# Gate and up products of the FFNs in two matmuls per weight block instead of three

## The chip, the core and the metric

The kernel runs on one core of a Trainium2 chip. Five engines work beside each other, each through its own instructions in order: TensorE (PE; its weight loads are listed apart, as PEld), VectorE (DVE), ScalarE (ACT), GpSimd (POOL) and SyncE (SP, which here only starts DMAs). They wait for each other by semaphores. Matmuls write PSUM, which has 8 banks of 512 fp32 columns on 128 partitions. The metric is the device time of one execution in microseconds (us).

## The reference, cut to what matters

256 tokens (SEQ) of width 1024 go through two layers, each with an FFN, a mixer of three branches and a second FFN, and then through one block with attention and 32 experts. All of it is fp32. The change is in the four FFNs alone:

```
def rmsnorm(x, g, eps=EPS):
    xf = x.astype(jnp.float32)
    y = xf * lax.rsqrt(jnp.mean(xf * xf, axis=-1, keepdims=True) + eps)
    return (y * g.astype(jnp.float32)).astype(x.dtype)
def swiglu(h, w_gate, w_up, w_down):
    return (jax.nn.silu(h @ w_gate) * (h @ w_up)) @ w_down
...
    for l in range(DEPTH):
        x = x + 0.5 * swiglu(rmsnorm(x, g_ffn1[l]), w_ffn1_gate[l], w_ffn1_up[l], w_ffn1_down[l])
...
        x = x + 0.5 * swiglu(rmsnorm(x, g_ffn2[l]), w_ffn2_gate[l], w_ffn2_up[l], w_ffn2_down[l])
```

`w_gate` and `w_up` are 1024 x 2816, `w_down` is 2816 x 1024.

## The kernel before, in words

Activations lie with channels on partitions and the 256 tokens along columns. To keep fp32 precision with fp32r matmuls, each factor is split into a high part (rounded to fp32r) and a low part (the rest), and a product is the sum of three: weight high by input high, weight high by input low, weight low by input high. `products` issues these three matmuls of 256 columns; each comes with its own load of a 128 x 128 weight block. The input of an FFN is `hs`, with both parts of a 128-channel chunk side by side: `hs[:, c, 0, :]` high, `hs[:, c, 1, :]` low.

Weights come in units of 128 x 1024 (eight blocks), three units to a tile of the ring that SyncE fills. For every unit ScalarE writes the high part (`round_unit`, into one of four buffers `u_hi`) and VectorE the low part (`low_unit`, `u_lo`). `round_unit(k)` waits until TensorE has started unit k - 3 (`unit_started`, raised by the first matmul of a unit), so rounding runs three units ahead. TensorE waits for `unit_lo` ahead of each unit.

The 2816 hidden channels are 22 tiles of 128. Tile i has a gate unit, an up unit and a down unit. TensorE's order is gate 0, up 0, a small matmul over the squares (`sum_partitions`, for the norm), gate 1, up 1, down 0, and then a loop (4 tiles in a pass) of gate i, up i, down i - 1; after the loop comes down 21. Gate and up of a tile share one PSUM bank, `(i - 1) % 4`: 256 columns each. Banks 4 to 7 collect the down products.

The norm is applied late. At the start of an FFN ScalarE takes the root of the mean square (`root`), VectorE the reciprocal (`recip_std`, into `rstd`). Per tile, VectorE multiplies the bank with `rstd` (`scale_of`, one operation of 512 columns into `gu`), ScalarE applies Silu to the gate half (`silu_of`), and VectorE multiplies the halves, rounds the result and takes the rest (`act_of`, three operations of 256 columns; they give `acts`, high and low). Down i waits for `act_ready` of tile i, and a unit's wait is all that holds TensorE elsewhere in the loop. ScalarE and VectorE work strictly in the order in which their operations are written: in the code of a tile, roundings and low parts stand between the steps on `gu`.

Of the kernel before, what the change touches and what calls it, by code (L numbers as in the profile page):

```python
# [11 lines left out]
ALU = mybir.AluOpType  # L12
# [98 lines left out]
def build(nc, stream, experts, x_in, konst_in, cpad_in, layer_in, lam_in, cols_in, relb_in, onehot_in, konst1_in,  # L111
          konst2_in, bias_rows, out):
    with ExitStack() as ctx:
# [7 lines left out]
        def sem(name):  # L121
            return ctx.enter_context(nc.semaphore(name))
# [156 lines left out]
        SSUM, DOWN = 2, 4  # L279
        SECOND_OUT = (0, 1, 6, 7)  # L280
# [23 lines left out]
        gu_ready, gu_scaled, silu_ready, act_ready = sem("gu_ready"), sem("gu_scaled"), sem("silu_ready"), sem("act_ready")  # L304
        act_made, act_rounded = sem("act_made"), sem("act_rounded")
# [62 lines left out]
        def f_count(l, f, i, g=0):  # L368
            return l * (2 * FF_TILES) + g * 4 + (f * FF_TILES + i + 1)
# [183 lines left out]
        def _(a):  # L553
# [35 lines left out]
            def root(q, eps):  # L589
                a.wait_ge(ssum_ready, q + 1)  # L590
                nc.scalar.activation(std[:, 0:TOK], ps[:, SSUM, 0:TOK], ACT.Sqrt, bias=eps_col[eps],
                                     scale=1.0 / D).then_inc(std_ready, 1)

            def ffn(l, f):
                k0 = (FFN1, FFN2)[f]

                def silu_of(i, g=0):
                    s = (i - 1) % 4
                    a.wait_ge(gu_scaled, f_count(l, f, i, g))
                    nc.scalar.activation(gu[:, s, 0, :], gu[:, s, 0, :], ACT.Silu).then_inc(silu_ready, 1)  # L600

                round_x(l * 3 + 2 * f, (LP_FFN1, LP_FFN2)[f])
                if f == 1:
                    round_unit(l, k0 + 2)
                round_unit(l, k0 + 3)
                round_unit(l, k0 + 4)
                root(l * 3 + 2 * f, EPS1)
# [3 lines left out]
                silu_of(0)  # L611
                round_unit(l, k0 + 6)
                round_unit(l, k0 + 7)
                silu_of(1)
# [377 lines left out]
        def _(v):  # L992
# [57 lines left out]
            def ffn(l, f, gain):  # L1050
                k0 = (FFN1, FFN2)[f]

                def scale_of(i, g=0):
                    s = (i - 1) % 4
                    v.wait_ge(gu_ready, f_count(l, f, i, g))
                    nc.vector.tensor_tensor(gu[:, s, :, :], ps[:, s, :].rearrange("p (a b) -> p a b", b=TOK), by_token(2), ALU.mult).then_inc(gu_scaled, 1)

                def act_of(i, g=0):
                    s = (i - 1) % 4
                    v.wait_ge(silu_ready, f_count(l, f, i, g))  # L1060
                    nc.vector.tensor_tensor(gu[:, s, 1, :], gu[:, s, 0, :], gu[:, s, 1, :], ALU.mult).then_inc(act_made, 1)
                    v.wait_ge(act_made, f_count(l, f, i, g))
                    nc.vector.tensor_copy(acts[:, s, 0, :], gu[:, s, 1, :]).then_inc(act_rounded, 1)
                    v.wait_ge(act_rounded, f_count(l, f, i, g))
                    nc.vector.tensor_tensor(acts[:, s, 1, :], gu[:, s, 1, :], acts[:, s, 0, :].bitcast(F32), ALU.subtract).then_inc(act_ready, 1)  # L1065
# [6 lines left out]
                recip_std(l * 3 + 2 * f)  # L1072
                scale_of(0)
                low_unit(l, k0 + 5)
                act_of(0)
                low_unit(l, k0 + 6)
                scale_of(1)
                low_unit(l, k0 + 7)
                act_of(1)
# [566 lines left out]
        def _(pe):  # L1646
# [9 lines left out]
            def sum_partitions(q):  # L1656
                pe.wait_ge(sqsum_ready, q + 1)
                mm_(ps[:, SSUM, 0:TOK], ones, sqsum[:, :], start=True, stop=True).then_inc(ssum_ready, 1)
# [23 lines left out]

            def project_tok(l, k, c, bank0, widths, last, h_count=None):
# [17 lines left out]
            def ffn(l, f):  # L1701
                k0 = (FFN1, FFN2)[f]

                def up_gate(i, k, g=0):
                    bank = (i - 1) % 4
                    project(l, k, ps[:, bank, 0:TOK], hs, g, h_count=l * 12 + (8 * f + 1) if i == 0 else None)
                    project(l, k + 1, ps[:, bank, TOK:2 * TOK], hs, g).then_inc(gu_ready, 1)
# [13 lines left out]
                sum_partitions(l * 3 + 2 * f)  # L1721
# [761 lines left out]
```

## Time and profile before

| | |
|---|---|
| median of 3 runs | 2680.25 us (2679.39 to 2680.74) |
| span of the profiled execution, first to last instruction | 2678.4 us |
| PE busy | 2580.5 us, 96% |
| DVE busy | 1507.2 us, 56% |
| ACT busy | 899.9 us, 34% |
| mean granted TensorE clock | 0.984 of full speed |

The profiled execution's own device time is not listed apart; its span lies 1.0 to 2.3 us under the times of the three runs. In the profile a row of a timeline has the start, the duration, engine, line, operation, output and inputs, and in brackets how long the engine had been idle and what ended that. A matmul's duration reaches from its start to its modelled end, and the next one starts before that; what a matmul costs in a row of them is the distance between two starts.

### The profile page before, as it was taken

How to read it: one execution, taken by the hardware profiler on the slowest of the kernel's cores; microseconds unless marked ns; L12 is line 12 of the kernel's file. 1: busy time of each engine (PE TensorE's matmuls, PEld its weight loads, DVE VectorE, ACT ScalarE, POOL GpSimd, SP SyncE). 2: the span in 40 equal slices, each digit the busy share in tenths (PEclk: the TensorE clock that was granted, in tenths of full speed). 3: DMA queues.
4: the chain of work that ended last, by engine and by line, in shares of the span. 5: the costliest groups of instructions: out<-in, count | busy, mean ns of one | idle time of the engine just before them, and what ended most of it. 6: DMA issues, size and time to landing. Idle time of an engine off the chain costs nothing.

```text
span 2678.4 us, 47640 instructions
## 1 busy us (share of the span) xinstructions
PE 2580.5 (96%) x19446; PEld 2091.0 (78%) x19447; DVE 1507.2 (56%) x2697; ACT 899.9 (34%) x1400; POOL 36.6 (1%) x24
## 2 busy tenths in 40 slices
PE   7999999999999999999999988999999999999998
PEld 6999699999999969999988878955555555555554
DVE  5666666666766666666676776534434434434344
ACT  4344454443444445443454544411111111111111
POOL 0000000000000000000000110000000000000000
PEclk9999999999999989999999998999999999999999
DMA  9644544454444445544454224689999999999997
GB/s 267 235 180 165 205 179 181 166 188 176 166 178 185 165 191 221 189 164 175 180 188 165 95 101 162 267 333 426 430 430 430 430 430 430 430 430 430 430 430 299
DMA packets 70926, 704.62 MB, mean 263 GB/s; under 512 B 11063, under 2 KB 11319, under 8 KB 14343
## 3 DMA queue, kind: packets, MB, share of 16 engines
q1 hardware_dynamic: 65736, 695.11, 64.8%
q0 software_dynamic: 5088, 8.05, 1.4%
q8 instruction: 76, 1.25, 0.2%
q14 instruction: 26, 0.21, 0.0%
HBM read 699.43 MB, written 3.67 MB: 263 GB/s over the span
## 4 chain that ended last, share of the span: by engine, by line
PE 76%; DMA 13%; DVE 6%; ACT 3%; issue 1%; SPq 0%; DVEq 0%; ACTq 0%
PE ps L1662 15%; PE ps L1665 15%; PE ps L1666 15%; DMA slot<-in_experts 13%; PE ps L2175 9%; PE ps L2199 5%; PE ps L2155 5%; PE ps L2212 2%; DVE u_lo L1002 2%; PE ps L1693 1%; PE ps L1696 1%; PE ps L1697 1%; PE ps L2185 1%; ACT u_hi L562 1%; ACT hs L585 1%
## 5 line engine op out<-in xcount | busy, mean ns | idle before, releaser
L1002 DVE TENSOR_TENSOR u_lo<-ring,u_hi 128x1024 fp32r<-128x1024 f32 x500 | 615.7, 1237 | 446.8 <-ACT u_hi L562 444.0
L562 ACT ACTIVATE u_hi<-ring 128x1024 fp32r<-128x1024 f32 x498 | 524.1, 1057 | 684.7 <-PE ps L1662 640.1
L1662 PE MATMUL ps<-hs,u_hi 128*128 128x256 f32 x2408 | 693.8, 288 | 18.4 <-DVE hs L1028 17.3
L1665 PE MATMUL ps<-hs,u_hi 128*128 128x256 f32 x2408 | 686.8, 285 | 0.0
L1666 PE MATMUL ps<-hs,u_lo 128*128 128x256 f32 x2408 | 686.4, 285 | 0.0
L1662 PEld LDWEIGHTS ps<-hs,u_hi 128*128 128x128 f32 x2408 | 467.7, 194 | 30.1 <-issue 19.6
L1665 PEld LDWEIGHTS ps<-hs,u_hi 128*128 128x128 f32 x2408 | 468.0, 194 | 0.4
L1666 PEld LDWEIGHTS ps<-hs,u_lo 128*128 128x128 f32 x2408 | 467.5, 194 | 0.0
L2175 PE MATMUL ps<-slot,xg 128*64 128x256 f32 x4032 | 461.0, 380 | 6.2 <-DMA slot<-in_experts 6.2
L2175 PEld LDWEIGHTS ps<-slot,xg 128*64 128x64 f32 x4032 | 287.7, 137 | 211.7 <-issue 66.3
L2199 PE MATMUL ps<-slot,eact 128*64 128x512 f32 x1008 | 244.2, 605 | 0.0
L1662 PE MATMUL ps<-acts,u_hi 128*128 128x256 f32 x704 | 199.8, 284 | 3.1 <-DVE acts L1065 3.1
L1666 PE MATMUL ps<-acts,u_lo 128*128 128x256 f32 x704 | 199.4, 283 | 0.0
L1665 PE MATMUL ps<-acts,u_hi 128*128 128x256 f32 x704 | 199.4, 283 | 0.0
L1538 DVE SCALAR_TENSOR_TENSOR y_tok<-ps,wt,y_tok 128x512 f32<-128x512 f32 x128 | 90.1, 746 | 193.8 <-PE ps L2212 193.8
L942 ACT ACTIVATE hid_tok<-ps 128x256 f32<-128x256 f32 x128 | 49.0, 383 | 396.6 <-PE ps L2175 396.6
L1662 PEld LDWEIGHTS ps<-acts,u_hi 128*128 128x128 f32 x704 | 135.3, 192 | 3.9 <-DVE acts L1065 3.9
L2155 PEld LDWEIGHTS ps<-place,h_tok 128*128 128x128 f32 x1024 | 119.7, 196 | 23.6 <-issue 23.6
L1665 PEld LDWEIGHTS ps<-acts,u_hi 128*128 128x128 f32 x704 | 135.3, 192 | 0.0
L1666 PEld LDWEIGHTS ps<-acts,u_lo 128*128 128x128 f32 x704 | 135.3, 192 | 0.0
L946 ACT ACTIVATE sig<-glu 128x128 f32<-128x128 f32 x128 | 39.6, 310 | 283.0 <-DVE glu L1564 283.0
L2199 PEld LDWEIGHTS ps<-slot,eact 128*64 128x64 f32 x1008 | 61.3, 136 | 93.7 <-issue 92.8
(368 smaller groups left out, 3027.5 us busy)
## 6 DMA issues: line engine op xcount, KB each, us to landing
slot<-in_experts SPq DMA_DIRECT2D x248, 1536.0 KB, 18.8
ring<-in_stream SPq DMA_DIRECT2D x184, 1536.0 KB, 6.4
extra_in<-in_experts SPq DMA_DIRECT2D x4, 1024.0 KB, 11.8
slot<-in_experts SPq DMA_DIRECT2D x4, 1024.0 KB, 4.9
bias<-bias_rows POOLq DMA_DIRECT2D x2, 1280.0 KB, 11.4
konst<-in_konst POOLq DMA_DIRECT2D x1, 2272.0 KB, 14.5
extra_out<-in_experts SPq DMA_DIRECT2D x4, 512.0 KB, 9.3
slot<-in_experts SPq DMA_DIRECT2D x4, 512.0 KB, 15.1
```

Of the source, the lines that this page charges most:

```text
L562: nc.scalar.activation(u_hi[buffer_of(l, k)][:, :], raw_unit(l, k), ACT.Copy).then_inc(unit_hi, 1)
L942: nc.scalar.activation(hid_tok[:, j % 2, :], ps[:, j % 2, 0:2 * P], ACT.Copy).then_inc(htok_copied, 1)
L946: nc.scalar.activation(sig[:, j % 2, :, :], glu[:, j % 2, :, :], ACT.Sigmoid, scale=ALPHA).then_inc(esig_ready, 1)
L1002: nc.vector.tensor_tensor(u_lo[b][:, :], raw_unit(l, kk), u_hi[b][:, :].bitcast(F32), ALU.subtract).then_inc(unit_lo, 1)
L1538: nc.vector.scalar_tensor_tensor(out=ys, in0=ps[:, banks[half], :], scalar=wt[:, t, 0, bass.ds(e, 1)], in1=ys, op0=ALU.mult, op1=ALU.add). ...
L1662: mm = mm_(dst, hi, x_hi, start=first, stop=False, skip_group_check=True)
L1665: mm_(dst, hi, x_lo, start=False, stop=False, skip_group_check=True)
L1666: return mm_(dst, lo, x_hi, start=False, stop=last, skip_group_check=True)
L2155: mm = mm_(ps[:, 2, c * CAP:(c + 1) * CAP], h_tok[:, t, c * P:(c + 1) * P], place[:, t, 0:CAP], start=t == 0, stop=t == TT - 1)
L2175: mm = mm_(ps[h * CAP:(h + 1) * CAP, j % 2, 0:2 * P], xg[:, b, k * PAIRS + c, :], w[:, at:at + 2 * P], start=k == 0 and c == 0, stop=k == ...
L2199: mm = mm_(ps[h * CAP:(h + 1) * CAP, 4, :], eact[:, j % 2, k, :], w[:, h * 512:h * 512 + 512], start=j == 0 and k == 0, stop=j == PAIRS - ...
L2212: mm_(ps[:, banks[h], :], placeT[rows, b, t * P:(t + 1) * P], outd[rows, :], start=True, stop=True).then_inc(scat_ready, 1)
```

## The change

Gate and up products are made by a new function. For each weight block one matmul of 512 columns multiplies the high part with both parts of the input (they lie side by side in `hs`) into a whole bank, and a second one of 256 columns adds the low part times the input's high part to the bank's first half. The product is then the sum of the bank's two halves. Gate and up need a bank each: `2 * (i % 2)` and the next one, so that two tiles are in flight where there were four banks of one tile each. `sum_partitions` of an FFN moves from bank 2 to bank 7.

ScalarE copies the second half of each bank to `gu` (`move_gate`, `move_up`), VectorE adds the first half to it. The gate is then multiplied with `rstd` and goes through Silu; after it, the gate is multiplied with `rstd` once more (for the up half, which is no longer scaled itself), and with the up sum. The products of the down units and of the mixer are as before.

```
+            def project_wide(l, k, bank, src, g=0, h_count=None):
+                hi, lo = unit(l, k, g)
+                for c in range(DC):
...
+                    b = slice(c * P, (c + 1) * P)
+                    mm = mm_(ps[:, bank, :], hi[:, b], src[:, c, :, :], start=c == 0, stop=False, skip_group_check=True)
+                    if c == 0:
+                        mm.then_inc(unit_started, 1)
+                    mm = mm_(ps[:, bank, 0:TOK], lo[:, b], src[:, c, 0, :], start=False, stop=c == DC - 1, skip_group_check=True)
...
                 def up_gate(i, k, g=0):
-                    bank = (i - 1) % 4
-                    project(l, k, ps[:, bank, 0:TOK], hs, g, h_count=l * 12 + (8 * f + 1) if i == 0 else None)
-                    project(l, k + 1, ps[:, bank, TOK:2 * TOK], hs, g).then_inc(gu_ready, 1)
+                    bank = 2 * (i % 2)
+                    project_wide(l, k, bank, hs, g, h_count=l * 12 + (8 * f + 1) if i == 0 else None).then_inc(gate_ready, 1)
+                    project_wide(l, k + 1, bank + 1, hs, g).then_inc(up_ready, 1)
```

On ScalarE:

```
+                def move_gate(i, g=0):
+                    a.wait_ge(gate_ready, f_count(l, f, i, g))
+                    nc.scalar.activation(gu[:, (i - 1) % 4, 0, :], ps[:, 2 * (i % 2), TOK:2 * TOK], ACT.Copy).then_inc(gate_moved, 1)
+                def move_up(i, g=0):
+                    a.wait_ge(up_ready, f_count(l, f, i, g))
+                    nc.scalar.activation(gu[:, (i - 1) % 4, 1, :], ps[:, 2 * (i % 2) + 1, TOK:2 * TOK], ACT.Copy).then_inc(up_moved, 1)
...
                         round_unit(l, kg + 3, g)
+                        move_gate(2 + s, g)
                         round_unit(l, kg + 4, g)
+                        silu_of(2 + s, g)
+                        move_up(2 + s, g)
                         round_unit(l, kg + 5, g)
-                        silu_of(2 + s, g)
```

On VectorE:

```
-                def scale_of(i, g=0):
+                def gate_of(i, g=0):
                     s = (i - 1) % 4
-                    v.wait_ge(gu_ready, f_count(l, f, i, g))
-                    nc.vector.tensor_tensor(gu[:, s, :, :], ps[:, s, :].rearrange("p (a b) -> p a b", b=TOK), by_token(2), ALU.mult).then_inc(gu_scaled, 1)
+                    v.wait_ge(gate_moved, f_count(l, f, i, g))
+                    nc.vector.tensor_tensor(gu[:, s, 0, :], ps[:, 2 * (i % 2), 0:TOK], gu[:, s, 0, :], ALU.add).then_inc(act_made, 1)
+                    v.wait_ge(act_made, made(i, g, 1))
+                    if i == 0:
+                        recip_std(l * 3 + 2 * f)
+                    nc.vector.tensor_tensor(gu[:, s, 0, :], gu[:, s, 0, :], rstd[:, 0:TOK], ALU.mult).then_inc(gu_scaled, 1)
...
                     v.wait_ge(silu_ready, f_count(l, f, i, g))
+                    nc.vector.tensor_tensor(gu[:, s, 0, :], gu[:, s, 0, :], rstd[:, 0:TOK], ALU.mult).then_inc(act_made, 1)
+                    v.wait_ge(up_moved, f_count(l, f, i, g))
+                    nc.vector.tensor_tensor(gu[:, s, 1, :], ps[:, 2 * (i % 2) + 1, 0:TOK], gu[:, s, 1, :], ALU.add).then_inc(act_made, 1)
+                    v.wait_ge(act_made, made(i, g, 3))
                     nc.vector.tensor_tensor(gu[:, s, 1, :], gu[:, s, 0, :], gu[:, s, 1, :], ALU.mult).then_inc(act_made, 1)
...
                         low_unit(l, kg + 3, g)
+                        gate_of(2 + s, g)
                         low_unit(l, kg + 4, g)
-                        scale_of(2 + s, g)
+                        act_of(2 + s, g)
                         low_unit(l, kg + 5, g)
-                        act_of(2 + s, g)
```

What moves is seen best in the order of the operations at the start of the first FFN; `u_hi_63` to `u_hi_66` are the four weight buffers. ScalarE before, from the rounding of unit 3 to that of unit 6:

```order
L562 ACTIVATE u_hi_66<-ring 128x1024
L562 ACTIVATE u_hi_63<-ring 128x1024
L591 ACT_TABLE_LOAD
L591 ACTIVATE std<-ps,konst 128x256
L609 ACTIVATE both_weight<-both_weight 128x8
L562 ACTIVATE u_hi_64<-ring 128x1024
L600 ACT_TABLE_LOAD
L600 ACTIVATE gu<-gu 128x256
L562 ACTIVATE u_hi_65<-ring 128x1024
```

ScalarE now, in the same place (line numbers are those of the changed kernel):

```order
L564 ACTIVATE u_hi_66<-ring 128x1024
L601 ACTIVATE gu<-ps 128x256
L564 ACTIVATE u_hi_63<-ring 128x1024
L605 ACTIVATE gu<-ps 128x256
L593 ACT_TABLE_LOAD
L593 ACTIVATE std<-ps,konst 128x256
L621 ACTIVATE both_weight<-both_weight 128x8
L564 ACTIVATE u_hi_64<-ring 128x1024
L610 ACT_TABLE_LOAD
L610 ACTIVATE gu<-gu 128x256
L601 ACTIVATE gu<-ps 128x256
L564 ACTIVATE u_hi_65<-ring 128x1024
```

The table load for the root stood behind the rounding of unit 4; it now stands behind the copy of up 0 as well, which waits for the end of the up unit.

VectorE before, from the low part of unit 4 to that of unit 6, where the first tile's activations are made:

```order
L1002 TENSOR_TENSOR u_lo_67<-ring,u_hi_63 128x1024
L1006 RECIPROCAL rstd<-std 128x256
L1056 TENSOR_TENSOR gu<-ps,rstd 128x512
L1002 TENSOR_TENSOR u_lo_68<-ring,u_hi_64 128x1024
L1061 TENSOR_TENSOR gu<-gu 128x256
L1063 CAST acts<-gu 128x256
L1065 TENSOR_TENSOR acts<-gu,acts 128x256
L1002 TENSOR_TENSOR u_lo_69<-ring,u_hi_65 128x1024
```

VectorE now, in the same place:

```order
L1018 TENSOR_TENSOR u_lo_67<-ring,u_hi_63 128x1024
L1077 TENSOR_TENSOR gu<-ps,gu 128x256
L1022 RECIPROCAL rstd<-std 128x256
L1081 TENSOR_TENSOR gu<-gu,rstd 128x256
L1018 TENSOR_TENSOR u_lo_68<-ring,u_hi_64 128x1024
L1087 TENSOR_TENSOR gu<-gu,rstd 128x256
L1089 TENSOR_TENSOR gu<-ps,gu 128x256
L1091 TENSOR_TENSOR gu<-gu 128x256
L1093 CAST acts<-gu 128x256
L1095 TENSOR_TENSOR acts<-gu,acts 128x256
L1077 TENSOR_TENSOR gu<-ps,gu 128x256
```

One multiplication of 512 columns has become four operations of 256 columns, one of them ahead of the reciprocal, and the second tile's gate step has moved ahead of the low part of unit 6.

## Rows read from the trace of the kernel before

**Rows 1.** The page: busy time, and the chain that ended last, by engine

```profile
PE 2580.5 (96%) x19446; PEld 2091.0 (78%) x19447; DVE 1507.2 (56%) x2697; ACT 899.9 (34%) x1400; POOL 36.6 (1%) x24
PE 76%; DMA 13%; DVE 6%; ACT 3%; issue 1%; SPq 0%; DVEq 0%; ACTq 0%
```

**Rows 2.** Timeline, PE: first matmul of a gate unit, of the down unit

```profile
101.96 0.28 PE L1662 MATMUL ps<-hs,u_hi 128*128 128x256 f32 x1
...
107.72 0.28 PE L1662 MATMUL ps<-acts,u_hi 128*128 128x256 f32 x1
```

**Rows 3.** Timeline, PE: 512-column matmuls of the mixer's projection

```profile
264.54 0.40 PE L1693 MATMUL ps<-u_hi,hs 128*128 128x512 f32 x1
...
272.71 0.39 PE L1693 MATMUL ps<-u_hi,hs 128*128 128x512 f32 x1
```

**Rows 4.** Busy by stretch: length, engines (instructions), granted clock, DMA share, GB/s

```profile
39.00:214.00 175.00, 175.00 (x1460) 175.00 (x1460) 110.68 (x144) 71.00 (x82) 1.97 (x2) 1.00 0.62 214
500.00:502.00 2.00, 2.00 (x10) 1.96 (x10) 1.70 (x5) 2.00 (x5) 0.00 (x0) 0.50 0.00 0
```

**Rows 5.** Timeline, PE, in the second of those stretches

```profile
500.03 0.41 PE L1665 MATMUL ps<-hs,u_hi 128*128 128x256 f32 x1
...
500.88 0.42 PE L1666 MATMUL ps<-hs,u_lo 128*128 128x256 f32 x1
```

**Rows 6.** Timeline, DVE and PE: the last tile of the first FFN

```profile
211.60 0.69 DVE L1056 TENSOR_TENSOR gu<-ps,rstd 128x512 f32<-128x512 f32 x1 [0.44 <-PE ps L1666]
212.81 1.23 DVE L1002 TENSOR_TENSOR u_lo<-ring,u_hi 128x1024 fp32r<-128x1024 f32 x1 [0.52 <-ACT u_hi L562]
213.95 0.42 DVE L1061 TENSOR_TENSOR gu<-gu 128x256 f32<-128x256 f32 x1
214.16 0.28 PE L1666 MATMUL ps<-acts,u_lo 128*128 128x256 f32 x1
214.73 0.42 DVE L1065 TENSOR_TENSOR acts<-gu,acts 128x256 fp32r<-128x256 f32 x1
215.21 0.39 PE L1662 MATMUL ps<-acts,u_hi 128*128 128x256 f32 x1 [0.77 <-DVE acts L1065]
215.43 0.28 PE L1665 MATMUL ps<-acts,u_hi 128*128 128x256 f32 x1
```

**Rows 7.** Who waited for the tile acts: engine, line: us, times

```profile
  PE ps L1662: 3.1, 4
```

**Rows 8.** Timeline, ACT, DVE, PE: start of the third FFN

```profile
702.37 1.28 ACT L591 ACT_TABLE_LOAD   x1
703.84 0.59 PE L1658 MATMUL ps<-sqsum,konst 128*128 128x256 f32 x2
704.47 0.47 ACT L591 ACTIVATE std<-ps,konst 128x256 f32<-128x256 f32 x1 [0.82 <-PE ps L1658]
704.98 1.75 DVE L1006 RECIPROCAL rstd<-std 128x256 f32<-128x256 f32 x1 [0.17 <-ACT std L591]
709.29 0.43 DVE L1065 TENSOR_TENSOR acts<-gu,acts 128x256 fp32r<-128x256 f32 x1
710.02 0.28 PE L1662 MATMUL ps<-acts,u_hi 128*128 128x256 f32 x1
```

**Rows 9.** Timeline, ACT and PE: the root in the first and second FFN

```profile
32.31 0.70 PE L1658 MATMUL ps<-sqsum,konst 128*128 128x256 f32 x2 [0.21 <-DVE sqsum L1014]
33.05 0.47 ACT L591 ACTIVATE std<-ps,konst 128x256 f32<-128x256 f32 x1 [1.30 <-PE ps L1658]
507.48 0.70 PE L1658 MATMUL ps<-sqsum,konst 128*128 128x256 f32 x2 [1.11 <-DVE sqsum L1014]
508.22 0.47 ACT L591 ACTIVATE std<-ps,konst 128x256 f32<-128x256 f32 x1 [2.21 <-PE ps L1658]
```

**Rows 10.** Groups by line and shape: PSUM read by ACT, DVE; busy us, mean ns

```profile
L942 ACT ACTIVATE hid_tok<-ps 128x256 f32<-128x256 f32 x128 | 49.0, 383 | 396.6 <-PE ps L2175 396.6
L1347 DVE TENSOR_TENSOR oas<-ps,oas 128x256 fp32r<-128x256 f32 x8 | 3.4, 421 | 2.1 <-ACT oas L818 2.1
```

More of the change, by code:

```diff
@@ L279, in build @@
         SSUM, DOWN = 2, 4
+        FSUM = 7
         SECOND_OUT = (0, 1, 6, 7)
@@ L303, in build @@
         qk_taken, gates_scaled = sem("qk_taken"), sem("gates_scaled")
-        gu_ready, gu_scaled, silu_ready, act_ready = sem("gu_ready"), sem("gu_scaled"), sem("silu_ready"), sem("act_ready")
-        act_made, act_rounded = sem("act_made"), sem("act_rounded")
+        gate_ready, gate_moved, up_ready, up_moved = sem("gate_ready"), sem("gate_moved"), sem("up_ready"), sem("up_moved")
+        gu_scaled, silu_ready, act_ready = sem("gu_scaled"), sem("silu_ready"), sem("act_ready")
+        act_made = sem("act_made")
         down_done = sem("down_done")
@@ L587, in round_x, with root @@
                     nc.scalar.activation(sq[:, 2 * b:2 * b + 2, :], x[:, 2 * b:2 * b + 2, :], ACT.Square).then_inc(sq_ready, 1)
-            def root(q, eps):
+            def root(q, eps, bank=SSUM):
                 a.wait_ge(ssum_ready, q + 1)
-                nc.scalar.activation(std[:, 0:TOK], ps[:, SSUM, 0:TOK], ACT.Sqrt, bias=eps_col[eps],
+                nc.scalar.activation(std[:, 0:TOK], ps[:, bank, 0:TOK], ACT.Sqrt, bias=eps_col[eps],
                                      scale=1.0 / D).then_inc(std_ready, 1)
@@ L605, in ffn @@
                 round_unit(l, k0 + 3)
+                move_gate(0)
                 round_unit(l, k0 + 4)
-                root(l * 3 + 2 * f, EPS1)
+                move_up(0)
+                root(l * 3 + 2 * f, EPS1, FSUM)
                 if l == 0 and f == 0:
@@ L611, in ffn @@
                 silu_of(0)
+                move_gate(1)
                 round_unit(l, k0 + 6)
+                silu_of(1)
+                move_up(1)
                 round_unit(l, k0 + 7)
-                silu_of(1)
                 with a.Fori(0, (FF_TILES - 2) // 4) as g:
@@ L1060, in act_of @@
                     v.wait_ge(silu_ready, f_count(l, f, i, g))
+                    nc.vector.tensor_tensor(gu[:, s, 0, :], gu[:, s, 0, :], rstd[:, 0:TOK], ALU.mult).then_inc(act_made, 1)
+                    v.wait_ge(up_moved, f_count(l, f, i, g))
+                    nc.vector.tensor_tensor(gu[:, s, 1, :], ps[:, 2 * (i % 2) + 1, 0:TOK], gu[:, s, 1, :], ALU.add).then_inc(act_made, 1)
+                    v.wait_ge(act_made, made(i, g, 3))
                     nc.vector.tensor_tensor(gu[:, s, 1, :], gu[:, s, 0, :], gu[:, s, 1, :], ALU.mult).then_inc(act_made, 1)
-                    v.wait_ge(act_made, f_count(l, f, i, g))
-                    nc.vector.tensor_copy(acts[:, s, 0, :], gu[:, s, 1, :]).then_inc(act_rounded, 1)
-                    v.wait_ge(act_rounded, f_count(l, f, i, g))
+                    v.wait_ge(act_made, made(i, g, 4))
+                    nc.vector.tensor_copy(acts[:, s, 0, :], gu[:, s, 1, :]).then_inc(act_made, 1)
+                    v.wait_ge(act_made, made(i, g, 5))
                     nc.vector.tensor_tensor(acts[:, s, 1, :], gu[:, s, 1, :], acts[:, s, 0, :].bitcast(F32), ALU.subtract).then_inc(act_ready, 1)
@@ L1071, in ffn @@
                 low_unit(l, k0 + 4)
-                recip_std(l * 3 + 2 * f)
-                scale_of(0)
+                gate_of(0)
                 low_unit(l, k0 + 5)
                 act_of(0)
+                gate_of(1)
                 low_unit(l, k0 + 6)
-                scale_of(1)
+                act_of(1)
                 low_unit(l, k0 + 7)
-                act_of(1)
                 with v.Fori(0, (FF_TILES - 2) // 4) as g:
@@ L1654, in sums, with sum_partitions @@
                 mm.then_inc(ssum_ready, 1)
-            def sum_partitions(q):
+            def sum_partitions(q, bank=SSUM):
                 pe.wait_ge(sqsum_ready, q + 1)
-                mm_(ps[:, SSUM, 0:TOK], ones, sqsum[:, :], start=True, stop=True).then_inc(ssum_ready, 1)
+                mm_(ps[:, bank, 0:TOK], ones, sqsum[:, :], start=True, stop=True).then_inc(ssum_ready, 1)
             def products(dst, hi, lo, x_hi, x_lo, first, last, begin=False):
@@ L1680, in project @@
                     mm = products(dst, hi[:, b], lo[:, b], src[:, c, 0, :], src[:, c, 1, :], c == 0, c == n - 1, begin=c == 0)
+                return mm
+            def project_wide(l, k, bank, src, g=0, h_count=None):
+                hi, lo = unit(l, k, g)
+                for c in range(DC):
+                    if h_count is not None and c % 2 == 0:
+                        pe.wait_ge(h_ready, h_count + c // 2)
+                    b = slice(c * P, (c + 1) * P)
[3 more added lines that the diff above has]
+                    mm = mm_(ps[:, bank, 0:TOK], lo[:, b], src[:, c, 0, :], start=False, stop=c == DC - 1, skip_group_check=True)
                 return mm
@@ L1720, in ffn @@
                 up_gate(0, k0)
-                sum_partitions(l * 3 + 2 * f)
+                sum_partitions(l * 3 + 2 * f, FSUM)
                 up_gate(1, k0 + 2)
```

2 lines of the change are left out of this document (added).

## The prediction

> **What bounds the kernel now.** I read the page first, for who is busy and which engine the chain of work follows: TensorE is busy 96% of the span and holds 76% of the chain, VectorE 6%, ScalarE 3% [rows 1]. Then the busy time by stretch: in the 175 us of an FFN's loop TensorE is busy in all 175, VectorE in 110.7, ScalarE in 71.0, DMA engines 62%, at full clock [rows 4]. So the loops of the four FFNs are bound by TensorE's stream of matmuls, and the question is what a matmul costs in it. That is read from the starts in the timeline, not from the durations (0.28 us), which overlap. From the first matmul of a gate unit to the first of the next down unit lie 48 matmuls of 256 columns and 5.76 us: 120.0 ns each [rows 2]. Of these, 256 columns at 2.4 GHz are 106.7 ns, and about 13 are a fixed part. The kernel also has the wide form, fp32r and 512 columns, in the mixer's projection, each with its own weight load: 36 of them in 8.17 us, 226.9 ns each [rows 3], which is 213.3 and again about 13.6.
>
> Last I looked at both ends of an FFN, where the down unit waits for `acts`. TensorE waited four times for them [rows 7], at down 21 of each FFN: VectorE's low part of the next unit stands ahead of `act_of`, so `acts` come at 215.15, when down 20's last matmul had started at 214.16 [rows 6]. The next two should have started at 214.28 and 214.40 and started at 215.21 and 215.43: 1.03 us lost, 0.10 of it in restarting. At down 0 nothing is lost, but it is close: `acts` end at 709.72, down 0 starts at 710.02 [rows 8].
>
> **The change part by part.**
>
> *The matmuls.* A weight block now costs one matmul of 512 columns and one of 256 in place of three of 256. By the two pitches that is 226.9 + 120.0 = 346.9 ns for 360.0: 13.1 ns saved. The columns are the same 768; what goes is one fixed part. There is no row where 512 and 256 columns alternate. Below, the saving is bounded by the half clock: there 256 columns cost (500.88 - 500.03) / 4 = 0.2125 us [rows 5], that is 256 at 1.2 GHz with no fixed part, so nothing would be saved. Above, it is bounded by all three fixed parts going, 40 ns. I take 13.1, since both forms show the same fixed part at the clock of the loops, which is the full one [rows 4].
>
> A rule of the Trainium skill (TensorE: Matmul & The Clock Gate, Back-to-back issue gap) gives the distance between warm matmuls as N / 2.4 + 2.5 ns, by which the dropped matmul would save 2.5 ns. The rows differ: 120.0 and 226.9 ns, where the rule has 109.2 and 215.8.
>
> Blocks: 4 FFNs x 22 tiles x 2 units x 8 = 1408. Tiles 0 and 1 are taken with the start below; 20 tiles in each FFN are left, 1280 blocks: 1280 x 13.1 ns = **16.8 us saved**.
>
> *The loop's other engines.* VectorE loses 0.69 us a tile (the 512-column scaling, [rows 6]) and gains four operations of 256 columns at 0.42 (with a PSUM operand 0.421, [rows 10]): +0.99. Its share of a tile was 110.7 / 175 x 8.64 = 5.46 us [rows 4]; now 6.45 of a period of 16 x 0.3469 + 24 x 0.120 = 8.43. ScalarE gains two copies of 0.383 [rows 10]: 71.0 / 175 x 8.64 = 3.51 becomes 4.27. Both fit. What hides their steps is the order: down i comes after gate and up of i + 1. With T the start of up i, I step through the code with these durations (0.05 for a semaphore, 0.45 from one dependent VectorE step to the next, 1.13 between the start of a low part and the next operation). `move_gate` T + 0.25 to 0.65; add and multiply to 1.6; rounding to 1.65, Silu to 2.1; low part 1.7 to 2.85; the second multiplication by `rstd` 2.85; up ends at T + 2.95 and `move_up` at 3.4; up sum 3.4, product 3.9, rounding 4.3, rest 4.7 to 5.1. `acts` are ready at T + 5.15. Down i starts at T + 2.78 + 2.88 + 5.55 = T + 11.2, so there are 6 us of cover, and the operations cost nothing in the loop; without it each 0.1 us past the cover would cost 8 us over 80 tiles. The banks are free in time too: gate i + 2 follows down i, which waits for the last reading of tile i.
>
> *The end.* For tile 21 there is no next gate and up: down 21 could start at T + 2.78 + 2.88 = T + 5.66, and `acts` come at T + 5.15, since `act_of` now stands ahead of the low part that delayed it. The wait goes: 4 x 1.03 = **4.1 us saved**. What is late next: the two low parts behind `act_of`, of units that are needed only after the norm's new input, and the second of them is tied to the start of down 21 as before. The bounds are 0 (`acts` 0.5 us later than I step) and 4.1.
>
> *The start.* Here VectorE's and ScalarE's new work is on the path. `root` stands behind `move_up(0)`, which waits for the end of up 0, and the table load of 1.28 us [rows 8] stands behind that. Third FFN: up 0 ended as `sum_partitions` began, 703.84; some 8 blocks at full clock make it 0.11 earlier; with the last matmul's tail (0.16), a semaphore, the copy (0.38) and the table load the root starts at about 705.65, not 704.47: +1.2. First FFN: TensorE had stood idle 0.21 before 32.31 [rows 9], up 0 ends at 31.97, the root starts at 33.7 instead of 33.05: +0.65. Second: idle 1.11 before 507.48, so copy and load end near 508.0, before the sum is there: the root stays at 508.22 [rows 9]. The fourth has the same pattern as the second. From the root's start to down 0 it was 5.55 us (704.47 to 710.02); now the chain is 0.51 to the reciprocal, 1.79 for it, 0.35 the multiplication, 1.13 the low part of unit 5, then 0.35, 0.45, 0.45, 0.33, 0.43 for `act_of` and 0.05: 5.84. TensorE is ready earlier than that and waits: +0.29 in each, and 0.10 for restarting. Sum: 1.2 + 0.65 + 4 x 0.39 = **3.4 us lost**. The gain in tiles 0 and 1 disappears in this wait. The bounds are a gain of 4 x 32 x 0.0131 = 1.7 (no wait) and a loss of 6.
>
> *Nothing else.* `sum_partitions` in bank 7 is read before down 0 writes there. What follows an FFN hangs on its end; the DMA queue refills a ring tile every 8.4 us instead of 8.6, at 62% load before [rows 4]. All four FFNs lie on the chain one behind the other, so the expert stage, where transfers hold the chain, starts earlier by the same time.
>
> Sum: 16.8 + 4.1 - 3.4 = 17.5 us. The profiled span of 2678.4 becomes 2660.9; the runs lie 1.0 to 2.3 us above it, and the median of 2680.25 becomes **2662.8 us** (-0.65%).
>
> **The rivals.**
>
> *The fixed part does not go with the matmul* (5%). If the 13 ns belong to the turn from one product to the next, a 512-column matmul that carries two products keeps both, and a block stays at 360 ns. For it: the half clock shows no fixed part at all [rows 5], so it is not a plain cost of issue. Against it: 512 columns show 13.6, not 27 [rows 3]. Only the terms of end and start are left, -4.1 and +3.4: about 2679.5, no change.
>
> *A small share of it goes* (3%). The two pitches leave open what part of the 13 ns is the matmul's own and what part comes with the change of weights, which the third product still needs; if a fifth is its own, 2.6 ns, the blocks save 3.4 us: 2676, no change that can be told. Against it again: each matmul of either form has a weight load, and both show the whole 13. The rule of the Trainium skill quoted above is of this kind: its 2.5 ns give 3.2 us.
>
> *VectorE becomes the bound of the loop* (5%), the slower case. Place: `gate_of` waits for a copy that ScalarE can start only after a unit's end, and VectorE is in order, so all behind it waits. If each step of the other engines is exposed (the copies 0.38 + 0.38, Silu 0.40, a rounding 1.06, the tails of gate and up 0.3 each), the period is 6.45 + 2.8 = 9.3 us instead of 8.43: 80 x 0.84 = 67 us, 2730. It decides where the period passes 8.64, the one of before, and is worse than before from about 8.65 on. Against it: the 6 us of cover, and VectorE's 23% of idle time.
>
> *The ends turn out badly* (8%): the wait at down 21 stays and the start loses 6 us. 16.8 - 6 = 10.8, some 2669.5; still faster.
>
> **How the numbers follow.** The forecast has 79%; its own range is 2659 to 2667: the ends' bounds (up to 4 us), the start's (-3 to +5, not both at once), and about 1.5 for stretches at half clock after each idle time, whose length I can't foretell. Reaching to the bad ends, the range is 2658 to 2670. A measurement of this kernel can tell about 0.2%, 5.4 us, from no change. Faster by more: forecast and bad ends, 87%; within it: 8%; slower: 5%.
>
> **What would show it.** Starts 0.227 us apart after a 512-column matmul and 0.120 after a 256-column one, a down unit every 8.43 us, no idle time of TensorE inside the loops; no wait at down 21; a wait for `acts` at each down 0, of up to 1.5 us, longest in the third FFN, and there the root near 1.2 us later. It is wrong if the block keeps 360 ns, or if TensorE waits for `acts` inside a loop.

## The result: half of the forecast gain, and the profile after

The changed kernel takes 2671.32 us (median of 6 runs, 2670.09 to 2674.28), the one before 2679.82 in runs beside it (6, 2678.86 to 2680.74): a ratio of 0.997, with a 95% interval of 0.9959 to 0.998. It is faster by 8.5 us where 17.5 were forecast, and the time lies outside the range. The profiled execution has a span of 2669.0 us against 2678.4, so 9.4 us are to be found in the two traces.

First the page: busy time with the number of instructions, the chain by engine, and the two matmuls of a weight block, to be read beside [rows 1].

```profile
PE 2570.4 (96%) x18038; PEld 2013.9 (75%) x18039; DVE 1586.6 (59%) x2961; ACT 957.5 (36%) x1576; POOL 36.6 (1%) x24
...
PE 78%; DMA 12%; DVE 7%; ACT 3%; issue 1%; SPq 0%; DVEq 0%; ACTq 0%
...
L1719 PE MATMUL ps<-hs,u_hi 128*128 128x512 f32 x1408 | 508.2, 403 | 10.9 <-DVE hs L1044 10.9
...
L1722 PE MATMUL ps<-hs,u_lo 128*128 128x256 f32 x1408 | 397.8, 283 | 0.0
```

The 1408 wide matmuls (512 columns) and the 1408 low ones (256) are there, 1408 fewer in all, and TensorE still holds the chain. VectorE and ScalarE are busy longer; VectorE's share of the chain goes from 6% to 7%, ScalarE's stays at 3%. Next the busy time of the first FFN's loop and of the stretch at half clock (columns as in [rows 4]).

```profile
44.00:211.00 167.00, 167.00 (x1094) 152.22 (x1094) 124.99 (x197) 81.58 (x118) 1.97 (x2) 1.00 0.60 210
498.00:500.00 2.00, 1.95 (x7) 1.12 (x5) 1.86 (x5) 2.00 (x6) 0.00 (x0) 0.50 0.00 0
```

TensorE is busy in all 167 us, at full clock, as before. So what is missing lies in the matmuls' own pace. In the timeline (start, duration) a gate and an up unit, the second of which ends where a down unit begins:

```profile
100.05 0.40 PE L1719 MATMUL ps<-hs,u_hi 128*128 128x512 f32 x1
100.29 0.28 PE L1722 MATMUL ps<-hs,u_lo 128*128 128x256 f32 x1
100.40 0.40 PE L1719 MATMUL ps<-hs,u_hi 128*128 128x512 f32 x1
...
103.63 0.40 PE L1719 MATMUL ps<-hs,u_hi 128*128 128x512 f32 x1
...
109.28 0.28 PE L1691 MATMUL ps<-acts,u_hi 128*128 128x256 f32 x1
```

From the first wide matmul (103.63) to the down unit (109.28) are 16 blocks and 5.65 us: 353 ns each, where 360.0 stood before [rows 2] and 346.9 were forecast. The next matmul starts about 236 ns after a wide one and 117 ns after a low one, neither of them the pitch of a stream of its own kind, 226.9 [rows 3] and 120.0.

Step by step, over all four FFNs, from the starts of the first matmuls of the units in both traces:

| step | forecast, us | trace, us | how read |
|---|---|---|---|
| blocks of tiles 2 to 21 | -16.8 | -8.7 | down 0 to down 20: 172.80 before, 170.64 after (a tile 8.64, now 8.527) |
| end | -4.1 | -4.1 | down 20 to the last matmul of down 21: 6.67, now 5.64 |
| start | +3.4 | +3.3 | first gate unit to down 0: +1.32, +0.48, +1.00, +0.50 |
| the rest | 0 | +0.2 | first FFN begins 1.05 later, mixers 1.5 shorter, expert stage 0.6 longer |
| sum | -17.5 | -9.3 | the spans give -9.4; the rest is rounding |

Only the first term came out far from its forecast, and its 8.1 us are nearly all of the difference. By the pace of the blocks 7.7 of them are missing; the other 0.4 are 0.10 in each FFN for restarting behind the wait at down 0 (the first tile behind it takes 8.62 to 8.63 us), which the prediction counted with the start. At the end of the first FFN (VectorE and TensorE) `acts` end at 213.89, while down 20 still has the matmuls of 214.35 to come; the starts go on 0.12 us apart into down 21, where 1.03 us were lost in [rows 6].

```profile
213.46 0.43 DVE L1095 TENSOR_TENSOR acts<-gu,acts 128x256 fp32r<-128x256 f32 x1
213.80 1.22 DVE L1018 TENSOR_TENSOR u_lo<-ring,u_hi 128x1024 fp32r<-128x1024 f32 x1
214.35 0.28 PE L1695 MATMUL ps<-acts,u_lo 128*128 128x256 f32 x1
214.47 0.28 PE L1691 MATMUL ps<-acts,u_hi 128*128 128x256 f32 x1
```

Who waited for `acts` (us, times) shows again four times, as in [rows 7], but now at down 0 of each FFN and nowhere else:

```profile
  PE ps L1691: 3.4, 4
```

And the start of the third FFN (ScalarE, VectorE, TensorE), beside [rows 8]:

```profile
699.57 0.38 ACT L605 ACTIVATE gu<-ps 128x256 f32<-128x256 f32 x1 [1.50 <-PE ps L1722]
699.87 0.70 PE L1687 MATMUL ps<-sqsum,konst 128*128 128x256 f32 x2 [0.33 <-DVE sqsum L1030]
699.97 1.28 ACT L593 ACT_TABLE_LOAD   x1
701.27 0.47 ACT L593 ACTIVATE std<-ps,konst 128x256 f32<-128x256 f32 x1
...
706.68 0.42 DVE L1095 TENSOR_TENSOR acts<-gu,acts 128x256 fp32r<-128x256 f32 x1
707.16 0.38 PE L1691 MATMUL ps<-acts,u_hi 128*128 128x256 f32 x1 [1.04 <-DVE acts L1095]
```

The table load follows up 0's copy, so the root starts 1.40 us after `sum_partitions` and not 0.63; from the root to down 0 it takes 5.89 instead of 5.55, and TensorE waits 1.04 of it. In the first FFN the root's step grew from 0.74 to 1.71, in the second and fourth it stayed at 0.74.

### The profile page after: what moved, and what is told of

Same layout as the page of the kernel before. It is cut to its first block, busy times and chain, and to the rows that moved or that the text cites. A ratio compares the mean times of both kernels' runs of the same rounds, so it can differ in the third digit from the quotient of the medians.

```text
span 2669.0 us, 45584 instructions
## 1 busy us (share of the span) xinstructions
PE 2570.4 (96%) x18038; PEld 2013.9 (75%) x18039; DVE 1586.6 (59%) x2961; ACT 957.5 (36%) x1576; POOL 36.6 (1%) x24
## 4 chain that ended last, share of the span: by engine, by line
PE 78%; DMA 12%; DVE 7%; ACT 3%; issue 1%; SPq 0%; DVEq 0%; ACTq 0%
PE ps L1719 12%; DMA slot<-in_experts 11%; PE ps L2217 10%; PE ps L1691 9%; PE ps L1694 9%; PE ps L1695 9%; PE ps L1722 6%; PE ps L2241 6%; PE ps L2197 5%; PE ps L2254 2%; DVE u_lo L1018 2%; PE ps L1735 1%; PE ps L1739 1%; PE ps L1738 1%; PE ps L2227 1%
## 5 line engine op out<-in xcount | busy, mean ns | idle before, releaser
L1719 PE MATMUL ps<-hs,u_hi 128*128 128x512 f32 x1408 | 508.2, 403 | 10.9 <-DVE hs L1044 10.9
L1719 PEld LDWEIGHTS ps<-hs,u_hi 128*128 128x128 f32 x1408 | 267.4, 190 | 77.0 <-issue 13.1
L1691 PE MATMUL ps<-hs,u_hi 128*128 128x256 f32 x1000 | 290.7, 291 | 6.2 <-DVE hs L1044 5.1
L1694 PE MATMUL ps<-hs,u_hi 128*128 128x256 f32 x1000 | 285.8, 286 | 0.0
L1691 PEld LDWEIGHTS ps<-hs,u_hi 128*128 128x128 f32 x1000 | 195.0, 195 | 14.4 <-issue 6.4
L1694 PEld LDWEIGHTS ps<-hs,u_hi 128*128 128x128 f32 x1000 | 195.1, 195 | 0.3
L1691 PEld LDWEIGHTS ps<-acts,u_hi 128*128 128x128 f32 x704 | 133.7, 190 | 8.5 <-DVE acts L1095 4.7
```

The source lines that it names most:

```text
L1691: mm = mm_(dst, hi, x_hi, start=first, stop=False, skip_group_check=True)
L1694: mm_(dst, hi, x_lo, start=False, stop=False, skip_group_check=True)
L1719: mm = mm_(ps[:, bank, :], hi[:, b], src[:, c, :, :], start=c == 0, stop=False, skip_group_check=True)
```

## The experiments

One more reading of the changed kernel gave the question. Just behind `sum_partitions` the same alternating stream is faster. Third FFN, the last wide matmul of gate 1 and the last of up 1:

```profile
702.83 0.40 PE L1719 MATMUL ps<-hs,u_hi 128*128 128x512 f32 x1
...
705.60 0.40 PE L1719 MATMUL ps<-hs,u_hi 128*128 128x512 f32 x1
```

8 blocks in 2.77 us: 346 ns, the forecast pitch. In the loops every unit shows 352.1 to 353.0 ns from wide matmul to wide matmul, in all four FFNs. So there are two rhythms. The explanations that I put against each other: the change of width itself costs the 6 ns (A); a 512-column matmul on this moving operand never reaches 226.9 (B); what runs directly ahead of a unit decides (C); the low matmul adds into columns that the wide one has just written, and how long ago matters (D); the loop's other operations slow the stream (E). All runs compute the whole reference; e4 and e8 add a small matmul whose result nobody reads. The kernel before took 2680.84 us (27 runs) beside e1 to e4, 2680.77 (9) beside e5 to e8, 2680.48 (9) beside e9 and e10.

**e1, e2, e3, e4: what sets the pace.** In e1 a unit multiplies its eight high parts first and then its eight low parts:

```
                     if c == 0:
                         mm.then_inc(unit_started, 1)
+                for c in range(DC):
+                    b = slice(c * P, (c + 1) * P)
                     mm = mm_(ps[:, bank, 0:TOK], lo[:, b], src[:, c, 0, :], start=False, stop=c == DC - 1, skip_group_check=True)
```

> In each gate and up unit the eight 512-column matmuls come first and the eight 256-column ones after them; the same matmuls, one change of width in a unit instead of fifteen. In the changed kernel a block of 512 + 256 costs 353 ns in the loops (236 + 117 by the starts), where the pure streams gave 227 + 120 = 347. Theory A, alternating widths costs some 6 ns a block: the starts go to 227 and 120, a tile takes 8.43 us instead of 8.53, and the kernel about 8 us less than the changed one, 2663. Theory B, the 512-column matmul is dearer here by itself (its operand is two pieces of 256 in hs, where the mixer's is one piece of 512 in the weights): the starts after a 512-column matmul stay at 233 or more, a tile at 8.53, the kernel at 2671.

Measured: 2676.58 us (10 runs), ratio 0.9983 (0.9973 to 0.9993). Two units of a loop in the timeline, eight matmuls to a row:

```profile
104.95 2.00 PE L1719 MATMUL ps<-hs,u_hi 128*128 128x512 f32 x8
106.80 1.11 PE L1724 MATMUL ps<-hs,u_lo 128*128 128x256 f32 x8
107.75 2.00 PE L1719 MATMUL ps<-hs,u_hi 128*128 128x512 f32 x8
109.59 1.12 PE L1724 MATMUL ps<-hs,u_lo 128*128 128x256 f32 x8
```

Eight wide ones take 1.84 us, 230 ns each on average: one by one they start 233, 236, 228, 233, 231, 226 ns apart and then settle at 227, so (B) is out; it is the change to wide ones that drags. A block is some 349 ns and a tile 8.467 us, 4.6 us less than in the changed kernel over 76 tiles. The kernel is slower than the changed one all the same: from the first gate unit to the gate unit of tile 2 the four FFNs lose 7.7 us. That the loss belongs to the starts is shown by e7 below; the reason that I see for it, not tested apart, is that all eight wide matmuls must have their chunk of `hs` there ahead of any low one.

In e2 the low part is added into the other half of the bank:

```
-  mm = mm_(ps[:, bank, 0:TOK], lo[:, b], src[:, c, 0, :], start=False, stop=c == DC - 1, skip_group_check=True)
+  mm = mm_(ps[:, bank, TOK:2 * TOK], lo[:, b], src[:, c, 0, :], start=False, stop=c == DC - 1, skip_group_check=True)
```

> The weight's low part is added to the second half of the bank instead of the first; the sum of the halves is the same. Theory D, what costs the 6 ns is PSUM: the 256-column matmul adds to columns that the one before it has written, and how long ago it wrote them matters: the pitch of a block changes by some ns either way and the tile leaves 8.53 us. Theories A and B: nothing changes, 353 ns a block, 8.53 us a tile, 2671.

Measured: 2672.05 us (6 runs), 0.9967 (0.9955 to 0.998), a tile 8.53 us, the starts of the blocks unchanged. So it makes no difference to which half the low part is added. The wide matmul has just written the second half too, so this alone does not put (D) out; e4 does.

e3 keeps the new banks, copies and sums, and takes two 256-column matmuls in place of the wide one:

```
-  mm = mm_(ps[:, bank, :], hi[:, b], src[:, c, :, :], start=c == 0, stop=False, skip_group_check=True)
+  mm = mm_(ps[:, bank, 0:TOK], hi[:, b], src[:, c, 0, :], start=c == 0, stop=False, skip_group_check=True)
...
+  mm_(ps[:, bank, TOK:2 * TOK], hi[:, b], src[:, c, 1, :], start=False, stop=False, skip_group_check=True)
```

> The changed kernel with its banks, copies and sums, but with three matmuls of 256 columns for a block as before, the low input part going to the bank's second half. It takes the matmul's term away and leaves those of start and end. If the gain in the loops is the dropped matmul's alone: 120 ns each, 8.64 us a tile, no wait at down 21 (-4.1), the waits at down 0 (+3): about 2679, the kernel before within 2 us. If copies and sums themselves slow TensorE in the loops (theory E): a tile takes more than 8.64 us, about 8.74, and the kernel about 2687.

Measured: 2680.35 us (10 runs), 0.9999 (0.9989 to 1.0008). Gate unit and down unit in the timeline:

```profile
103.88 0.28 PE L1719 MATMUL ps<-hs,u_hi 128*128 128x256 f32 x1
...
109.64 0.28 PE L1691 MATMUL ps<-acts,u_hi 128*128 128x256 f32 x1
```

16 blocks in 5.76 us: 360.0 ns, a tile 8.64, exactly as before the change, with all its new operations in place. They cost a stream of narrow matmuls nothing, which speaks against (E); e4 shows the same for the alternating stream. There is no wait at down 21 here either, and the longer starts take back what that gives, which is why nothing is left. What the change gains beyond that is the wide matmul alone.

e4 leaves the changed kernel as it is and puts a short fp32 matmul ahead of each gate unit of the loops, as `sum_partitions` stands ahead of the fast units:

```
                     for s in range(4):
+                        mm_(ps[:, 2 * (s % 2), 0:32], ones, ones_tok[:, 0:32], start=True, stop=True)
                         up_gate(2 + s, k0 + 5 + 3 * s, g)
```

> One small fp32 matmul of 32 columns more ahead of each gate unit in the loops (into the bank that the gate unit then overwrites). In the changed kernel units 2 and 3, which follow the fp32 matmul over the squares, run at 346 ns a block, all units in the loops, which follow a down unit, at 353. Theory C, a stream of alternating widths falls into one of two rhythms by what ran ahead of it: gate and up in the loops go to 346 ns, 16 x 7 = 0.11 us a tile saved for what the small matmul costs (0.1 to 0.3 us), the tile at 8.5 to 8.7 us. Theories A and B: blocks stay at 353 ns and the tile gets longer by the small matmul alone, 8.65 to 8.85 us.

Measured: 2680.02 us (10 runs), 0.9998 (0.9988 to 1.0007). The added matmul, the first block behind it, the start of the second, and the down unit:

```profile
103.95 0.30 PE L1768 MATMUL ps<-konst 128*128 128x32 f32 x2
104.09 0.47 PE L1719 MATMUL ps<-hs,u_hi 128*128 128x512 f32 x1
104.40 0.28 PE L1722 MATMUL ps<-hs,u_lo 128*128 128x256 f32 x1
104.52 0.40 PE L1719 MATMUL ps<-hs,u_hi 128*128 128x512 f32 x1
...
109.72 0.28 PE L1691 MATMUL ps<-acts,u_hi 128*128 128x256 f32 x1
```

From 104.52 to 109.72 are 15 blocks: 346.7 ns, in gate and up alike. The stream still changes its width at every matmul, still adds into the same columns, and runs beside the same operations of the other engines, so none of these holds it at 353: (A) as a fixed price, (D) and (E) are out. A short matmul ahead of a unit can switch the rhythm, which is (C), but the instructions ahead do not decide alone. In the second FFN of this same run tile 1 stands directly behind `sum_partitions`, as in the changed kernel. Second and eighth wide matmul of its gate unit:

```profile
510.01 0.40 PE L1719 MATMUL ps<-hs,u_hi 128*128 128x512 f32 x1
...
512.13 0.40 PE L1719 MATMUL ps<-hs,u_hi 128*128 128x512 f32 x1
```

Six blocks in 2.12 us: 353 ns, in its up unit as well, and so again in the fourth FFN, where the first and the third have 347.

Nothing is gained by the added matmul: from 103.95 to 104.52 pass 0.57 us for the added matmul and one block, 0.22 more than a block alone, and 16 x 6.5 ns = 0.10 come back. A tile is 8.64.

**e5: the start by itself.** `root` is moved ahead of `move_up(0)`, so that the table load no longer stands behind up 0's end:

```
                 round_unit(l, k0 + 4)
-                move_up(0)
                 root(l * 3 + 2 * f, EPS1, FSUM)
...
+                move_up(0)
                 round_unit(l, k0 + 5)
```

> The changed kernel with ScalarE's root ahead of the copy of up 0 at the start of an FFN, so that its table load no longer waits for the end of up 0. In the changed kernel the root starts 1.71 us after the small matmul over the squares in the first FFN and 1.40 in the third, 0.74 in the other two, as in all four before the change. If the start's loss is the table load behind the copy: 0.74 in all four, down 0 about 1.0 and 0.65 us earlier in the first and third, 1.6 us in all: 2669.7. If the loss hangs on VectorE's longer chain alone (rival): no change, 2671.3.

Measured: 2668.63 us (2668.02 to 2668.82, 5 runs), 0.9955 (0.9941 to 0.9968). Third FFN, ScalarE and then TensorE:

```profile
695.59 1.28 ACT L593 ACT_TABLE_LOAD   x1
698.06 0.48 ACT L593 ACTIVATE std<-ps,konst 128x256 f32<-128x256 f32 x1 [1.19 <-PE ps L1687]
```

```profile
704.09 0.39 PE L1691 MATMUL ps<-acts,u_hi 128*128 128x256 f32 x1 [0.52 <-DVE acts L1095]
```

The load now lies under the wait, and the root comes 0.74 us after `sum_partitions` in all four FFNs. From the first gate unit to down 0 the first FFN is 0.83 us shorter than in the changed kernel, the third 0.53. The medians differ by 2.7, with overlapping intervals (0.9959 to 0.998 for the changed kernel). Of the 2.8 us between the profiled spans these 1.4 are the edit's; 1.7 lie ahead of it, as the first FFN begins at 23.72 and not 25.43 (24.39 before the change), a start that differs from one execution to the next.

**e6: the other way to change width less often.** Every second block takes its low part first, so that the order is 512, 256, 256, 512:

```
-                    mm = mm_(ps[:, bank, :], hi[:, b], src[:, c, :, :], start=c == 0, stop=False, skip_group_check=True)
+                    if c % 2:
+                        mm_(ps[:, bank, 0:TOK], lo[:, b], src[:, c, 0, :], start=False, stop=False, skip_group_check=True)
+                    mm = mm_(ps[:, bank, :], hi[:, b], src[:, c, :, :], start=c == 0, stop=c == DC - 1, skip_group_check=True)
...
+                    if c % 2 == 0:
+                        mm_(ps[:, bank, 0:TOK], lo[:, b], src[:, c, 0, :], start=False, stop=False, skip_group_check=True)
```

> The changed kernel with the order of the two matmuls turned in every second block, so that the widths run 512, 256, 256, 512, 512, 256, ...: half as many changes of width. The same matmuls. If each change of width costs its 3 ns (theory A): about 350 ns a block in the loops, a tile at 8.48 us. If the stream falls into a rhythm that what ran ahead of it sets (theory C): the block stays near 353 (a tile at 8.53) or comes to 346 (8.42).

Measured: 2666.46 us (one run), a tile 8.453 us, some 349 ns a block on average. One pair of each kind in the timeline:

```profile
103.07 0.62 PE L1721 MATMUL ps<-hs,u_hi 128*128 128x512 f32 x2
103.53 0.28 PE L1725 MATMUL ps<-hs,u_lo 128*128 128x256 f32 x1
103.64 0.28 PE L1720 MATMUL ps<-hs,u_lo 128*128 128x256 f32 x1
103.76 0.63 PE L1721 MATMUL ps<-hs,u_hi 128*128 128x512 f32 x2
```

Two wide ones go 0.46 us and two low ones 0.23. It has e1's gain in the loops, and not its loss at the starts, as a wide matmul is followed by a low one of the same chunk.

**e7: both.** e1's order in the loops alone, with e5's root.

```
-  up_gate(2 + s, k0 + 5 + 3 * s, g)
+  up_gate(2 + s, k0 + 5 + 3 * s, g, apart=True)
```

> Root ahead of the copy, and in the loops alone the eight 512-column matmuls of a unit ahead of the eight 256-column ones; tiles 0 and 1 keep the alternating order, since there the 256-column ones fill the waits for the input. With the tile of 8.47 us that the grouped order showed, 4 x 19 x 0.06 = 4.5 us under the changed kernel, and 1.6 from the root: 2665. If the loss of the fully grouped kernel (2676.6) came from the loops and not from units 0 and 1 (rival): no better than 2671.

Measured: 2666.46 us (2664.42 to 2667.34, 5 runs), 0.9946 (0.9932 to 0.9959), a tile 8.467. It is 2.2 us below e5 by the medians and 3.7 by the profiled spans, where the tile alone would give 4.6. From the first gate unit to down 0 each FFN takes what it takes in e5 within 0.14 us, so e1's loss was that of its starts.

**e8: does the break have to be fp32?** The added matmul of e4, now in the type of the stream (fp32r), 32 columns:

```
+  mm_(ps[:, 2 * (s % 2), 0:32], hs[:, 0, 0, 0:P], hs[:, 0, 0, 0:32], start=True, stop=True, skip_group_check=True)
```

> As the kernel with the small fp32 matmul ahead of each gate unit in the loops, but the small matmul of 32 columns is of fp32r, one pass like its neighbours. If any short matmul between a down unit and a gate unit sets the faster rhythm: blocks at 346.5 ns behind it. If it takes fp32's break (theory C in its narrow form): blocks stay at 353 ns and the tile is about 0.1 us longer than 8.53.

Measured: 2677.41 us (one run). Two tiles that follow each other, the added matmul and the second and eighth wide one behind it:

```profile
103.54 0.18 PE L1768 MATMUL ps<-hs 128*128 128x32 f32 x1
104.00 0.40 PE L1719 MATMUL ps<-hs,u_hi 128*128 128x512 f32 x1
106.08 0.40 PE L1719 MATMUL ps<-hs,u_hi 128*128 128x512 f32 x1
...
112.07 0.18 PE L1768 MATMUL ps<-hs 128*128 128x32 f32 x1
112.53 0.40 PE L1719 MATMUL ps<-hs,u_hi 128*128 128x512 f32 x1
114.65 0.40 PE L1719 MATMUL ps<-hs,u_hi 128*128 128x512 f32 x1
```

Six blocks take 2.08 us in the first tile (347 ns) and 2.12 in the second (353), and so on in turn: every second tile is fast, in gate and up. So the type isn't the condition, and here too the same instructions ahead give both rhythms (the tiles in turn differ in their banks, 0 and 1 or 2 and 3; tile 1 in e4 has both rhythms in the same banks). There is nothing in between: from the second wide matmul on, units come at 346.1 to 346.7 or at 352.7 to 353.3. What sets one or the other is not settled by these runs.

**e9, e10: the best version.** e9 is e6 with e5's root:

```
-                move_up(0)
                 root(l * 3 + 2 * f, EPS1, FSUM)
...
+                move_up(0)
...
+                    if c % 2:
+                        mm_(ps[:, bank, 0:TOK], lo[:, b], src[:, c, 0, :], start=False, stop=False, skip_group_check=True)
```

> The two better orders together: widths 512, 256, 256, 512, ... and the root ahead of the copy of up 0. From the looks at each alone (a tile of 8.453 us; the root at 0.74 us after the small matmul in all four FFNs): loops 4 x 19 x 0.074 = 5.6 us and starts some 1.6 us under the changed kernel's 2671.3: 2664. If the gains don't add: 2666.5, as of the order of widths alone.

Measured: 2663.06 us (2661.44 to 2665.49, 5 runs), 0.9934 (0.992 to 0.9947). e10 also lets the first tile's activation go ahead of preparing unit k0+5, on ScalarE and on VectorE:

```
-                round_unit(l, k0 + 5)
+                move_up(0)
                 silu_of(0)
+                round_unit(l, k0 + 5)
...
                 gate_of(0)
-                low_unit(l, k0 + 5)
                 act_of(0)
+                low_unit(l, k0 + 5)
```

> Beside that, the first tile's activations are made ahead of the low part of unit 5 on VectorE, and its Silu ahead of the rounding of unit 5 on ScalarE. If the chain from the root to down 0 (6.03 us, 5.55 before the change) is VectorE's own queue, it loses the 1.13 us of the low part but waits for Silu: about 5.4, then TensorE's own gate 1 and up 1 set down 0: 0.5 to 0.7 us in each FFN, 2 to 3 us, 2661.5. Rival: the first low part that is late (unit 5, wanted 2.9 us after down 0 starts) makes TensorE wait there instead: no gain, 2664.

Measured: 2661.56 us (2660.05 to 2661.68, 5 runs), 0.9927 (0.9913 to 0.9941): faster than both kernels. Third FFN, ScalarE, then TensorE:

```profile
695.00 0.47 ACT L593 ACTIVATE std<-ps,konst 128x256 f32<-128x256 f32 x1 [1.22 <-PE ps L1687]
695.37 0.38 ACT L605 ACTIVATE gu<-ps 128x256 f32<-128x256 f32 x1
```

```profile
700.47 0.39 PE L1691 MATMUL ps<-acts,u_hi 128*128 128x256 f32 x1
```

No idle time stands ahead of down 0 any more. From the root to down 0 it takes 5.47 us in all four FFNs, where it was 6.03 in e9: 4 x 0.56 = 2.2 us, of which the medians show 1.5; the two intervals overlap, so that e10 beats e9 is read from the trace.

## Why the prediction missed

**The matmuls: the failed step.** "By the two pitches that is 226.9 + 120.0 = 346.9 ns for 360.0: 13.1 ns saved." The two pitches are those of streams of one width. The prediction said that no row has 512 and 256 columns in turn, gave 0 to 40 ns as bounds, took a value between them, and then left these bounds out of its own range, which held only the ends' and the starts'. Measured: 353 ns in the loops, 7.0 ns saved, -8.7 us for -16.8 (-9.1 without the restarting at down 0). The fast rhythm of 346 to 347 does exist (behind `sum_partitions`, in e4, in every second tile of e8): the sum of two pitches was a pace that this stream can have, and not the one that it took behind every down unit of the changed kernel. 6 ns over 1280 blocks are 7.7 us, nearly all of what is missing.

The trace of the kernel before held a warning. The 226.9 ns of [rows 3] were read from the fourth wide matmul of the projection on. The first one starts directly behind a 256-column one:

```profile
263.72 0.28 PE L1666 MATMUL ps<-hs,u_lo 128*128 128x256 f32 x1
263.84 0.40 PE L1693 MATMUL ps<-u_hi,hs 128*128 128x512 f32 x1
```

From 263.84 to 264.54 are three starts and 0.70 us, 233 ns each. Later in the mixer, where six 512-column and six 384-column matmuls take turns, the wide ones of the group at 333.20 start 224 to 236 ns apart. So a wide matmul near a change of width was already dearer there than in a long stream of its own.

The rival in which a small share of the fixed part goes was given 2.6 ns and 3%; the measured share, 7.0 of 13.1, lies between it and the forecast. The time itself comes nearest to the rival in which the ends turn out badly (2669.5), but not by its mechanism: the wait at down 21 is gone and the start lost 3.3 us, not 6.

The spacing rule that the prediction quoted from the Trainium skill (TensorE: Matmul & The Clock Gate, Back-to-back issue gap), which that section calls the gap of an isolated matmul, would by estimate have saved 2.5 ns a block; the trace shows 7.0 in the loops and 13 to 14 in the fast rhythm.

**The half clock: right.** The lower bound was read there, and in the changed kernel's stretch at clock 0.50 a block takes 0.64 us (in the second FFN wide ones start at 499.34 and 499.98), which is 768 columns at 1.2 GHz: nothing is saved there. The same section of the Trainium skill has the spacing at the lower clock as N / 1.2 with no fixed part; the trace agrees, 427 + 213 ns.

**The loop's other engines: right.** VectorE is busy 124.99 / 167 x 8.527 = 6.38 us a tile (6.45 stepped), ScalarE 4.17 (4.27). TensorE waits nowhere in a loop, and e3 shows the price of all the new operations to be nothing. The rival with VectorE as the bound did not come.

**The end: right.** -4.1 as forecast, and e3, which has that part of the change without the wide matmul, has no wait at down 21 either.

**The start: right in its mechanism, and in its sum in part by luck.** The root is late where it was said to be, by 0.77 in the third FFN (1.2 stepped) and 0.97 in the first (0.65), and not in the others; e5 takes both away by moving the root alone. The two misses nearly cancel, which is luck: TensorE's idle time ahead of `sum_partitions`, a sign of how early up 0 ended, is now 0.33 us in the third FFN (none before) and 0.02 in the first (0.21 before). So the longest wait came in the first FFN (1.36 us) and not, as was said, in the third (1.04). From the root to down 0 it takes 0.34 to 0.48 more (0.29 stepped), and restarting costs the 0.10 that was stepped.

**What stays open.** Why the alternating stream has two rhythms, and what picks one. Shown is that a short matmul ahead can switch it, that the same instructions ahead can give either (tile 1 in e4, the loops of e8), and that the columns written, the type of the added matmul, the other engines' operations and the alternation as such do not fix it. An added matmul also shifts the moment at which a unit begins; no run tells that apart from what ran ahead. e1 and e6, which change width less often, come out between the two.

## What to carry to other kernels

A pitch read from a stream of one shape is not its price in a mixed stream (here 236 and 117 ns where the pitches were 226.9 and 120.0). Where the trace has no row of the mix, the bounds of the term belong in the range, the rows next to a change of shape are worth reading, and one run of the mix settles it. Where a change shortens a bound engine's work, the order of the mixed instructions is worth trying by itself; here a tile went from 8.64 to 8.527 us by the change, and on to 8.453 by the order. And a small operation put ahead of a table load moves the load too: a step that waits for a sum should have its table loaded while it waits.

## What the runs showed of the hardware

- An fp32r stream of 512 and 256 columns in turn, each with its own weight load, runs at 346.1 to 347.5 or at 352.1 to 353.3 ns a pair at full clock, with nothing in between, in the loops of all four FFNs (from a unit's second wide matmul on; changed kernel, e4, e8). A short matmul ahead of a unit can set the first (fp32 in every tile of e4's loops, fp32r in every second one of e8's), but tile 1 behind the same fp32 matmul shows either (e4).
- Behind 256-column matmuls a stream of 512-column ones needs some six to settle: 233, 236, 228, 233, 231, 226, then 227 ns (e1); 233, 235, 228, 234, 230, 226 at the start of the mixer's projection in the kernel before.
- At half clock neither width shows a fixed part: 427 and 213 ns (changed kernel, second FFN).
